# Layer 1's modulations beside stages without expert rows, and the freed slots put into the expert choices

## The diff under test

1. The first modulation of layer 1 moves from the filter's phase to the phase of the output product of layer 0's context, with 3 buffers. Its result goes to a new tile `g.scales[1]`. The second moves from a phase of its own to the recurrence of layer 1's latent tokens, with 4 buffers, as layer 0 does it.
2. The 42 slots of the phase that goes, and 8 of the latent input product, go to the choice for the latent tokens of layer 0 (87 + 12 becomes 129 + 20). The last choice has 128 slots beside it for 87.
3. In the first phase the parameters' transposes, which stood ahead of the modulation's products, now stand behind them; the wait for the constants moves ahead.

```diff
@@ class Constants
-    span = (0.0, 0.1)
+    span = (-0.7, 1.16)
@@ Constants.tensor
         pe.transpose(self.ps[:, 0:2 * KD], self.crow[:, :], g.ident[0:2 * KD, 0:2 * KD]).then_inc(self.tp_done, 1)
-        yield
         pe.wait_ge(self.cond_done, 1)
+        yield
         pe.wait_ge(g.params_in, 16 * len(self.wide))
@@ Constants.vector
+        ve.wait_ge(self.loaded, 16 * (len(self.consts) + DEPTH))
         yield
...
-        ve.wait_ge(self.loaded, 16 * (len(self.consts) + DEPTH))
@@ class Modulation
-        self.out = g.mod[:, self.first:self.first + self.groups, :]
+        self.out = g.mod[:, self.first:self.first + self.groups, :] if which else g.scales[l]
@@ broadcast_row
-        mm = pe.matmul(ps[:, j, :], ..., g.mod[at:at + 2, part // 2, :], start=True, stop=True)
+        mm = pe.matmul(ps[:, j, :], ..., (g.mod[at:at + 2, part // 2, :] if part > 1 else g.scales[g.layer][at:at + 2, 0, :]), start=True, stop=True)
@@ mixers
-                ph.run(*([Modulation(ph, 0, 1, 4, g.rows.acc)] if (l, w) == (0, 0) else []), RwkvChunks(ph, l, w), rows=rows["chunks"])
+                ph.run(*([Modulation(ph, l, 1, 4, g.rows.acc)] if idle else []), RwkvChunks(ph, l, w), rows=rows["chunks"])
...
-                with phase(nc, g) as ph:
+                with phase(nc, g, idle) as ph:
                     recurrence = RwkvOutput(ph, l, lora)
-                    ph.run(recurrence, OutputProjection(ph, w, recurrence.mixed), rows=rows["out"])
+                    ph.run(recurrence, OutputProjection(ph, w, recurrence.mixed), *([Modulation(ph, 1, 0, 3, g.rows.acc[:, 0:1, :])] if (l, w) == (0, 0) else []), rows=rows["out"])
@@ program
-                ph.run(FilterSpectrum(ph, 1, tables, bases, own=True), Modulation(ph, 1, 0, 6), rows=CONTEXT["scale"], head=5)
+                ph.run(FilterSpectrum(ph, 1, tables, bases, own=True), rows=CONTEXT["filter"])
+        g.layer = 1
         mixers(nc, g, 1, 0, CONTEXT)
-        with phase(nc, g) as ph:
-            ph.run(Modulation(ph, 1, 1, 6), rows=CONTEXT["gates"], head=5)
...
-        choose(nc, g, 1, 1, H[0], none | FIRST)
+        choose(nc, g, 1, 1, H[0], none | LAST)
@@
-LATENT = dict(norm1=5, project=38, hyena=14, attend=28, operands=9, chunks=40, out=18, norm2=5, select=87, after=8, lead=12)
-CONTEXT = dict(scale=30, norm1=7, project=45, operands=14, chunks=56, gates=42)
-PLAN = [(87, 7), (5, 6), (38, 4), (14, 5), (28, 5), (9, 6), (40, 5), (18, 3), (5, 6), (99, 7),
-        (30, 5), (7, 6), (45, 5), (14, 6), (56, 6), (42, 4), (87, 7)]
+LAST = dict(select=128, after=4, lead=0)
+LATENT = dict(norm1=5, project=30, hyena=14, attend=28, operands=9, chunks=40, out=18, norm2=5, select=129, after=8, lead=20)
+CONTEXT = dict(filter=30, norm1=7, project=45, operands=14, chunks=56)
+PLAN = [(87, 7), (5, 6), (30, 4), (14, 5), (28, 5), (9, 6), (40, 5), (18, 3), (5, 6), (20, 4), (129, 7),
+        (30, 5), (7, 6), (45, 5), (14, 6), (56, 6), (128, 7)]
```

More of the change, by code:

```diff
@@ L338, in tensor @@
         pe.transpose(self.ps[:, 0:2 * KD], self.crow[:, :], g.ident[0:2 * KD, 0:2 * KD]).then_inc(self.tp_done, 1)
+        pe.wait_ge(self.cond_done, 1)
         yield
-        pe.wait_ge(self.cond_done, 1)
         pe.wait_ge(g.params_in, 16 * len(self.wide))
@@ L445, in broadcast_row @@
         at = 64 * (part % 2) + 32 * j
-        mm = pe.matmul(ps[:, j, :], g.ident[at:at + 2, at + cond:at + cond + 1].to_broadcast([2, P]), g.mod[at:at + 2, part // 2, :], start=True, stop=True)
+        mm = pe.matmul(ps[:, j, :], g.ident[at:at + 2, at + cond:at + cond + 1].to_broadcast([2, P]), (g.mod[at:at + 2, part // 2, :] if part > 1 else g.scales[g.layer][at:at + 2, 0, :]), start=True, stop=True)
     return mm
@@ L2144, in program @@
         g.mod = sb("mod", [P, 3, BANK])
+        g.scales = [g.mod[:, 0:1, :], sb("scales", [P, 1, BANK])[:]]
+        g.layer = 0
         g.one = sb("one", [P, 2])
```

## The program it belongs to

```python
for i in range(DEPTH):                      # DEPTH = 2
    sh1, sc1, g1, sh2, sc2, g2 = jnp.split((c_s @ mod_w[i] + mod_b[i])[:, None, :], 6, axis=-1)
    csh1, csc1, cg1, csh2, csc2, cg2 = jnp.split(cc_s @ mod_w[i] + mod_b[i], 6, axis=-1)
    hl = rmsnorm(xl, norm1_g[i]) * (1.0 + sc1) + sh1        # the same for the context
    ml, mc = token_mixer(hl, hc, lp, not last)              # Hyena | RWKV7 | window attention, @ w_out
    xl = xl + g1 * ml
    h2l = rmsnorm(xl, norm2_g[i]) * (1.0 + sc2) + sh2
    # peer_ffn: scores of 8 heads, top 16 of each, so 128 experts of 16384 for each token
    act = gelu(einsum('cd,chkd->chk', xc, u[eidx]))
    out = einsum('chk,chkd->cd', gate * act, v[eidx])
    xl = xl + g2 * out                                      # layer 0 does the context too
```

## The kernel as it stood

| stretch (us from the span's start) | what runs | length |
|---|---|---|
| 190.8 to 290.1 | recurrence of layer 0 context, with 16 weight blocks of a modulation, no slots | 99.3 us |
| 290.1 to 332.2 | output product of layer 0 context, no slots | 42.1 us |
| 602.3 to 718 | input product of layer 0 latent, 38 slots | about 116 us |
| 1120.5 to 1476.1 | norm and choice of layer 0 latent, 5 + 99 slots | 355.6 us |
| 1476.1 to 1579.0 | filter and first modulation of layer 1 (8 blocks), 30 slots | 102.9 us |
| 1962.9 to 2087.4 | second modulation of layer 1 (16 blocks), 42 slots | 124.5 us |
| 2331.7 to 2373.5 | output product of layer 1 latent, no slots | 41.8 us |

### One profiled run, no edit

The page is one execution under the profiler, slowest core; times in us unless marked ns, Lnnn a source line. Parts: engine busy times, 40 slices in busy tenths (PEclk is TensorE's granted clock), DMA queues, the critical chain, the costliest instruction groups (busy, mean ns, idle before and its releaser), DMA issues. The chain is left out here.

```text
span 3132.9 us, 35814 instructions
## 1 busy us (share of the span) xinstructions
PE 2338.7 (75%) x12623; PEld 1297.9 (41%) x12623; DVE 2039.1 (65%) x4532; ACT 606.0 (19%) x1459; POOL 1731.0 (55%) x1578
## 2 busy tenths in 40 slices
PE   5979777688759878776667688479787766766666
PEld 3756542265336445322234255137475422222222
DVE  2453699776778756987566676433545998565654
ACT  2331121121322111211111222013421221110101
POOL 1000367767667655777677677520002677777775
PEclk8989899999879989988889799689798998888889
DMA  6243599999888988999999889963015999999998
GB/s 244 80 142 138 198 338 360 364 401 406 283 287 316 360 322 305 351 356 351 392 387 392 317 306 366 398 265 119 1 56 173 329 364 365 410 408 378 408 405 333
DMA packets 296997, 953.52 MB, mean 304 GB/s; under 512 B 28885, under 2 KB 87411, under 8 KB 290293
## 3 DMA queue, kind: packets, MB, share of 16 engines
q0 software_dynamic: 221792, 805.49, 68.1%
q1 hardware_dynamic: 73332, 143.08, 12.8%
q10 hardware_dynamic: 1696, 2.67, 0.2%
HBM read 950.07 MB, written 1.05 MB: 304 GB/s over the span
## 5 line engine op out<-in xcount | busy, mean ns | idle before, releaser
L1941 PE MATMUL expert_sum<-expert_rows,diag 128*128 128x512 f32 x2240 | 1233.6, 689 | 517.2 <-DMA expert_rows<-in_peer_v,experts 455.8
L1915 POOL DMA_INDIRECT expert_rows<-in_peer_u,experts x768 | 863.3, 1124 | 844.8 <-DVE experts L1789 496.5
L1915 POOL DMA_INDIRECT expert_rows<-in_peer_v,experts x768 | 850.5, 1107 | 326.0 <-issue 202.6
L1941 PEld LDWEIGHTS expert_sum<-expert_rows,diag 128*128 128x128 f32 x2240 | 445.4, 215 | 1187.0 <-DMA expert_rows<-in_peer_v,experts 731.0
L1986 DVE CUSTOM_DVE_ANT_0 expert_rows<-expert_rows,H 128x1024 f32<-128x1024 f32 x512 | 616.6, 1223 | 223.8 <-DMA expert_rows<-in_peer_u,experts 197.3
L1986 DVE CUSTOM_DVE_ANT_0 expert_rows<-expert_rows,mix 128x1024 f32<-128x1024 f32 x256 | 309.0, 1224 | 118.2 <-DMA expert_rows<-in_peer_u,experts 92.2
L2006 DVE SCALAR_TENSOR_TENSOR side_sum<-expert_rows,weight,side_sum 128x1024 f32<-128x1024 f32 x202 | 259.6, 1285 | 75.7 <-DMA expert_rows<-in_peer_v,experts 74.0
L583 PE MATMUL z_ps<-HT,w_in_ring 128*128 128x256 f32 x1184 | 273.3, 389 | 7.2 <-PEq L218 3.7
L1960 ACT ACTIVATE diag<-ident,weight 128x128 f32<-128x128 f32 x560 | 193.4, 391 | 412.4 <-DVE weight L1992 192.0
L583 PEld LDWEIGHTS z_ps<-HT,w_in_ring 128*128 128x128 f32 x1184 | 230.9, 196 | 59.8 <-issue 23.6
L1663 PE MATMUL query_ps<-HT,S 128*128 128x256 f32 x768 | 184.8, 398 | 45.1 <-DMA S<-in_peer_wq 36.6
(11 more groups left out here) (653 smaller groups left out, 2642.3 us busy)
## 6 DMA issues: line engine op xcount, KB each, us to landing
mod_w<-in_mod_w SPq DMA_DIRECT2D x40, 1024.0 KB, 8.3
w_in_ring<-in_w_in SPq DMA_DIRECT2D x25, 1536.0 KB, 13.0
S<-in_peer_wq SPq DMA_DIRECT2D x24, 1024.0 KB, 11.0
w_out<-in_w_out SPq DMA_DIRECT2D x12, 1024.0 KB, 9.5
expert_rows<-in_peer_u,experts POOLq DMA_INDIRECT x768, 6.5
expert_rows<-in_peer_v,experts POOLq DMA_INDIRECT x768, 11.3
expert_rows<-in_mod_w SPq DMA_DIRECT2D x8, 1024.0 KB, 10.6
dft<-in_k_dft SPq DMA_DIRECT2D x3, 1024.0 KB, 10.4
```

The costliest lines, as they stand in the source:

```text
L1915: po.indirect_dma_start(out=self.ring[:, r.n % RING, :], out_offset=None, in_=g.tables[r.table], in_offset=bass.IndirectOffsetOnAxis(ap=se ...
L1941: mm = pe.matmul(self.acc[:, j, :], self.diag[:, v.rank % DIAGS, :], self.ring[:, v.n % RING, j * BANK:(j + 1) * BANK], start=first, stop= ...
```

## A guess before measuring

DMA was taken to set the pace where expert rows move (393 GB/s), VectorE beside the choice (352 GB/s). The terms -124.5 - 21 + 109 - 12 - 20 + 10 + 18 - 6 - 8 gave -54.5 us: 3077 us, range 3040 to 3115.

## On the chip

The kernel needs nearly the same time, 0.46% more.

The changed kernel takes 3137.63 us (median of 17 runs, 3128.04 to 3160.58), the kernel before 3130.06 us (17 runs, 3110.91 to 3154.46): a ratio of 1.0046, with an interval of 1.0026 to 1.0067. It is slower by about 14 us, where 3077 us were forecast; the interval leaves out 1, but the change stays within 1 per cent, to which the forecast had given a chance of 0.2. A second set, on another chip, gave 1.0057 (1.0028 to 1.0086).

A forecast was written before the change was run, and what follows sets the result against it.

The forecast's parts named there:

- The whole gain beside rows: Stretch with gathered expert rows: the terms -124.5, -21, +109, -12 and -20 us of the forecast's sum.
- The filter's phase: Phase that held layer 1's first modulation: loses 8.4 MB of weights, 21 us at 393 GB/s.
- The choice: Layer 0's choice of experts: 50 added slots cost 134 us, less 25 us as VectorE stops being the limit: +109.
- The phase with 42 slots and 16 weight blocks: Phase of layer 1's second modulation, which goes away altogether: -124.5 us.
- the recurrence ahead of it: Layer 1's context recurrence: 25 rows fewer, worth 34 us by bytes, capped by its own work at 20 us saved.
- The latent input product: Latent input product: 8 slots lighter but held by TensorE too, so it loses 12 us.
- The output phase: Output phase of 42 us taking in eight blocks, whose loads queue behind w_out's: +18 us.
- The latent recurrence: Layer 1's latent recurrence takes sixteen products of 1.2 us of TensorE each; about half hides, so +10 us.
- The first products: Start of the kernel: the first products start before 23.47 us, worth -6 us.
- The last choice: Last choice of experts, stretched: -8 us.
- The strongest way to end slower: Choice crawls at 352 GB/s (149 us), recurrence and input product save nothing, moved modulations cost 35 us: 3170 us in all.
- 28 us of costs: The forecast's added times for the moved modulations: 10 us in layer 1's latent recurrence, 18 us in the output phase.

## Looking back

### Why the prediction was wrong

The main cause of the measured outcome: the move of layer 1's first modulation left TensorE standing at the head of two phases, waiting for loads. In the output phase the first weight block stood at the head of TensorE's program, and TensorE waited 17.12 us for it where it had waited 1.55 and 3.08. In the filter's phase the five slots that had stood ahead of the stage's own products went away with the modulation, and TensorE waited 14.3 us for a table. With only these two orders mended (the modulation begun at 0.3 of the output phase, the five slots back) and both modulations still moved, the kernel took 0.9946 of the time before, where the changed kernel took 1.0046: 31 us came back. That is as good as with both modulations left beside rows, 0.9952. Of the 31 us, 12 show in the output phase and 5 to 9 in the filter's; the rest lies in rows that vary too much to place it, and the two orders were not mended one by one.

Five kernels, as ratios to the kernel before, show how the moves add up:

| | second modulation beside rows | second in the latent recurrence |
|---|---|---|
| first modulation beside rows, five slots at the filter's head | 0.9952 | 0.9964 |
| first in the output phase, no slots at the head | 1.0042 | 1.0046 (changed; 1.0057 in the other set) |
| first in the output phase, begun later, five slots at the head | not run | 0.9946 |

From the first row to the second, moving the first modulation costs 0.0082 to 0.0093 or 26 to 29 us; along a row, moving the second costs 0.0004 to 0.0015, at most 5 us and within the intervals. The stages say the same. With the first alone moved the output phase grew by 23.5 us and the stretch with rows did not shrink (1735.8 to 1739.4 us); with the second alone the latent mixer of layer 1 grew by 23.6 and the stretch shrank by 23.9. The rest of the change (slots out of the latent input product, more ahead of the choice, a stretched last choice, the order of the first products) is worth 15 us: 26 to 29, and 1 to 5, less 15, gives 12 to 19 us, and 14 and 18 were measured.

Why 54.5 us less was forecast is another question, and it is answered stage by stage. The second profile of the changed kernel has a span of 3134.8 us, 1.9 more than the one before the change. That is 56.4 us off the forecast: 23.0 in the stretch with rows, 14.2 in the last choice, 8.8 in the latent recurrence, 5.6 in the output phase and 5.2 in the first products. Point by point:

- **The whole gain beside rows, forecast at 68.5 us: the step that failed.** The stretch with rows went from 1755.3 us to 1728.3 and 1709.8, so it gave back 27.0 and 45.5 us, and of that about 20 came from the slots alone (1735.8 us with both modulations still beside rows). Two terms of the sum were mis-sized, the filter's phase and the choice. The slots' places and the phase that went away did what was forecast.
- **The filter's phase, forecast at -21 us** by its 8.4 MB at 393 GB/s: it took 101.9 and 106.5 us for the 106.2 before, so -4.3 and +0.3. The wait of 14.3 us at its head ate the gain. With the five slots back it was 97.3 us, and 93.8 in the kernel without layer 1's modulations: 9 to 12 us and not 21 even so, as the DMA then moved 344 GB/s over the phase, where it had moved 373 to 398 with the weights.
- **The choice, forecast at +109 us for 50 more slots:** 130.9 and 123.2 were measured. VectorE was relieved as forecast (38 of 50 us busy for 42), but the DMA rose only to 340 to 375 GB/s in most of the choice, not to 393. So VectorE alone did not hold it at 352 GB/s. A row of the kernel before already spoke against that: in the choice of layer 0's context VectorE is busier still, 48.47 of 50 us, and the DMA moves 370. What holds the rate in a choice stays open. (The columns here and below: window and length in us, busy us of TensorE, its weight loads, VectorE, ScalarE and GpSimd, TensorE's clock, share of the DMA, GB/s.)

```profile
450.00:500.00 50.00, 34.29 (x69) 13.32 (x69) 48.47 (x147) 8.87 (x22) 39.05 (x36) 0.90 0.99 370
```

- **The phase with 42 slots and 16 weight blocks, forecast at -124.5 us, and the recurrence ahead of it, -20:** both together lost 138.0 and 150.8 us, about as forecast; 13.4 and 26.2 of it are the mixer's. What the sum did not price is that this phase was a good place for rows. The DMA ran at 412, 377 and 414 GB/s over its first 87 us and fell only in the last 37, and its slots went to a choice that runs at 340 to 375. In the changed kernel the last gathers are done before the recurrence of layer 1's context is, and the DMA moves 2 and 0 GB/s over the last 28 us (42 and 0 in the second profile). The forecast had that in its cap of 20 us, so it does not explain the miss. The phase as it was before the change:

```profile
1963.00:1990.00 27.00, 10.30 (x17) 3.23 (x20) 9.55 (x13) 1.43 (x5) 15.73 (x16) 0.62 1.02 412
1990.00:2010.00 20.00, 9.63 (x28) 2.71 (x24) 7.91 (x13) 1.57 (x5) 8.98 (x9) 0.67 1.03 377
2010.00:2050.00 40.00, 26.52 (x84) 7.03 (x76) 18.27 (x23) 3.06 (x10) 24.34 (x22) 0.82 1.02 414
2050.00:2087.00 37.00, 27.70 (x94) 7.60 (x92) 16.57 (x14) 0.80 (x2) 8.56 (x8) 0.89 0.74 300
```

- **The latent input product, forecast at -12 us for 8 slots less:** it lost 10.2 and 13.1, from its first load to the last table behind it (115.8 us before, 105.6 and 102.7 after). This was right. The rest of the latent mixer lost 7 us more.
- **The output phase, forecast at +18: 23.6 us.** The mechanism was the forecast one, loads queued behind those of the output weights, but it was sized too low: 12.5 us of TensorE's waits and 9 to 10 of products. With the modulation begun at 0.3 of the phase it costs 11.5 us.
- **The latent recurrence, forecast at +10, as half of the products would hide: 18.2 and 18.8, and 19 to 24 between kernels with the first modulation in the same place.** Nothing of the products hid, and that half of them would had no row behind it. In the recurrence TensorE was busy 70.5 of 84 us before and 87.6 of 102 after: 17.1 us more work, 1.07 for each of 16 products, and its idle time stayed at 13.5 and 14.4 us. Idle time in a phase was not room for work here. A likely reading, which no run took apart, is that those gaps are the links of a chain between engines, and a product put between two links delays the next.
- **The first products, -6:** they begin at 7.08 us, where they began at 23.47, and the first modulation is summed at 33.57, where it was 38.45. But the stretch up to the recurrence took 187.9 and 190.0 us for 190.8, and 187.5 in a run with the old order: nothing that can be measured.
- **The last choice, -8, for which no reason was given:** nothing either; 759.9 to 771.0 us with 128 slots, 759.4 and 767.0 with 87. The 14.2 us of this stage in the sum above are the 8, and 6 of what executions vary.
- **The strongest way to end slower** (a choice that stays at 352 GB/s, nothing saved in the recurrence and the input product, 35 us for the moved modulations, 3170 us in all) had the right place. The moved modulations cost 42 us, 7 more than it said, but it let the stretch with rows gain nothing, and that gained 27.0 and 45.5. The wait at the head of the filter's phase stood in none of its terms.

The range of 3040 to 3115 us rested on one sum in which the choice's term, +109, took a rate of 393 GB/s that was read in the mixer behind the choice, not in a choice. The kernel without layer 1's modulations took 3076 us, about where the forecast stood with 28 us of costs in it.

The Trainium skill, on the page "DMA: Bandwidth & Descriptors", section "Bandwidth", says that for transfers between HBM and SBUF the HBM side binds at about 358 GB/s, and ties this figure to both cores of an HBM domain streaming at once. It gives 435 GB/s as the ceiling of the SBUF ports. This case's kernel runs on one core, and its trace does not show 358 GB/s as a limit: rows alone ran at 408 and 409 GB/s over 100 us. It stays under the second figure.

### What to carry to other kernels

The first use of a fresh load should not stand at the head of an engine's program: in the output phase 12 us of 24 came back with nothing but a later start, and with the five slots at the filter's head as well, 31 us in all. Weights beside a stretch of gathered rows cost less than their bytes (10 to 15 us for 8.4 MB, where 393 GB/s gives 21), while in a phase that TensorE sets they cost the whole time of their products, even if the DMA there is idle. Before moving such work, ask what the old place did besides: here the phase that went away moved rows at up to 414 GB/s, and the slots that led the filter's phase covered a wait.

### What the runs showed of the hardware

The same row stretch runs at different rates in different executions of one kernel. Rows alone, in the two profiles of the changed kernel (the first from 2743 us, the second the same stretch 16 us earlier):

```profile
2743.00:2843.00 100.00, 67.21 (x112) 25.03 (x112) 58.01 (x90) 10.70 (x30) 78.89 (x70) 0.83 0.98 364
2843.00:2943.00 100.00, 60.99 (x105) 22.26 (x106) 54.57 (x83) 8.84 (x29) 77.82 (x73) 0.88 0.98 376
2943.00:3043.00 100.00, 57.68 (x118) 19.75 (x117) 61.06 (x91) 11.15 (x35) 76.21 (x79) 1.00 1.03 409
```

```profile
2727.00:2827.00 100.00, 65.04 (x112) 23.11 (x112) 57.18 (x90) 10.70 (x30) 78.76 (x70) 0.86 0.97 362
2827.00:2927.00 100.00, 64.16 (x110) 23.27 (x108) 58.44 (x87) 9.70 (x31) 77.12 (x76) 0.86 1.01 394
2927.00:3027.00 100.00, 70.84 (x120) 27.29 (x120) 59.61 (x91) 10.68 (x33) 76.21 (x79) 0.83 1.03 408
```

The middle 100 us moved 37.6 MB in one and 39.4 in the other, with the same program and the same rows, and the share of the DMA hardly tells them apart (0.98 and 1.01). What decides it stays open. It goes with executions of one kernel that spread over 30 us here, and it is why a change of 14 us had to be read from many runs and from the stages without rows.
